# Third attention of a two-block transformer: the sink as a column of scores, the band mask inside VectorE's maximum, two table blocks moved to an earlier stage

## What was changed

The scores get one more column (at T) that holds sink / scale, so the maximum and the exponential's sum take the sink in; it is written by VectorE for t = 0 and 1 of each head, once for each of the two buffers, and stays for t = 2 to 5. The band mask is no longer added by TensorE: for t < 4 VectorE's maximum becomes an operation that adds a mask row to the scores in place and keeps the maximum. The mask grows from 128x384 to 128x1154 numbers, loaded in two transfers, and VectorE, not TensorE, waits for it. Table blocks 11 and 12 are made in the second feed-forward's output product, 13 to 15 stay in the third attention.

```diff
--- before.py
+++ after.py
@@ -950,8 +950,8 @@
     at += T * (slots - 2)
     probT = c.tmp[:, 1, :, :]
     small = c.stat[:, 0, 0:8 * slots].rearrange("p (a b) -> p a b", a=slots)
-    negated = c.stat[:, 0, 64:80]
-    mask = c.view(at, 3 * 128) if window else None
+    sunk = c.stat[:, 0, 64:80]
+    masks = (c.stat[:, 1, 0:641], c.stat[:, 0, 128:641]) if window else None
     units = []
     for i in range(rounds):
         for j in range(per):
@@ -968,15 +968,18 @@
     TP = c.P[:, 2, :]
     O = [c.P[:, 3, 0:128], c.P[:, 3, 512:640]]
     width = lambda n: 128 * len(units[n][3])
-    scores = lambda n: S[n % 2][:, T - width(n):T]
+    extra = 1 if sink is not None else 0
+    wide = lambda n: width(n) + extra
+    scores = lambda n: S[n % 2][:, T - width(n):T + extra]
     sem = {n: c.sem(f"{name}_{n}") for n in
-           ("const", "sinks", "score", "top", "negpeak", "prob", "sinkexp", "total", "inv",
+           ("const", "sinks", "sink_in", "score", "top", "negpeak", "prob", "inv",
             "unit", "turned", "probT", "o", "ocopied")}
     with nc.Block() as block:
         if window:
             @block.sync
             def _(sp):
-                sp.dma_start(mask, c.ins["window_mask"]).then_inc(sem["const"], 16)
+                sp.dma_start(masks[0], c.ins["window_mask"][:, 0:641]).then_inc(sem["const"], 16)
+                sp.dma_start(masks[1], c.ins["window_mask"][:, 641:1154]).then_inc(sem["const"], 16)
 
         @block.gpsimd
         def _(pool):
@@ -991,29 +994,21 @@
 
         @block.tensor
         def _(pe):
-            if window:
-                pe.wait_ge(sem["const"], 16)
             if rope:
                 pe.wait_ge(sem["const"], 4)
 
             def score(n):
 
                 i, j, t, tiles = units[n]
-                edges = [x for x in tiles if window and x < 4 and x != t and t < 4]
                 if n >= 2:
                     pe.wait_ge(sem["prob"], n - 1)
                 w = width(n) - CTX
                 segs = ([(LAT - w, LAT, tiles[0] * 128)] if w else []) + [(LAT, T, LAT)]
                 for a, b, key in segs:
                     last = nc.tensor.matmul(S[n % 2][:, a:b], q(i, j, t), k(i, j, key, key + b - a), start=True,
-                                            stop=rope is None and not (edges and key < LAT), skip_group_check=window)
+                                            stop=rope is None, skip_group_check=window)
                     if rope:
                         last = nc.tensor.matmul(S[n % 2][:, a:b], rope[0](i, t), rope[1][j][:, key:key + b - a], start=False, stop=True)
-                    if key < LAT:
-                        for x in edges:
-                            to, of = a + 128 * (x - tiles[0]), 128 * (x - t + 1)
-                            last = nc.tensor.matmul(S[n % 2][:, to:to + 128], c.ident[:, :], mask[:, of:of + 128], start=False,
-                                                    stop=x == edges[-1], skip_group_check=True)
                 last.then_inc(sem["score"], 1)
 
             def flip(n):
@@ -1047,16 +1042,11 @@
         def _(act):
             def exps(n):
 
-                i, j = units[n][0:2]
                 act.wait_ge(sem["negpeak"], n + 1)
                 if n >= slots:
                     act.wait_ge(sem["turned"], n - slots + 1)
-                nc.scalar.activation(prob[n % slots][:, 0:width(n)], scores(n), ACT.Exp, bias=small[:, n % slots, 1:2], scale=scale,
+                nc.scalar.activation(prob[n % slots][:, 0:wide(n)], scores(n), ACT.Exp, bias=small[:, n % slots, 1:2], scale=scale,
                                      accum_out=small[:, n % slots, 2:3]).then_inc(sem["prob"], 1)
-                if sink is not None:
-                    h = i * per + j
-                    nc.scalar.activation(small[:, n % slots, 3:4], negated[:, h:h + 1], ACT.Exp, scale=-1.0,
-                                         bias=small[:, n % slots, 1:2]).then_inc(sem["sinkexp"], 1)
 
             def copy(n):
 
@@ -1080,35 +1070,36 @@
         @block.vector
         def _(dve):
             if sink is not None:
-                nc.vector.tensor_scalar(negated, sink, -1.0, None, ALU.mult).then_inc(sem["sinks"], 1)
+                nc.vector.tensor_scalar(sunk, sink, 1.0 / scale, None, ALU.mult).then_inc(sem["sinks"], 1)
                 dve.wait_ge(sem["sinks"], 1)
 
+            if window:
+                dve.wait_ge(sem["const"], 32)
+
             def peak(n):
 
-                i, j = units[n][0:2]
+                i, j, t, _ = units[n]
                 dve.wait_ge(sem["score"], n + 1)
                 if n >= slots:
                     dve.wait_ge(sem["unit"], n - slots + 1)
-                nc.vector.reduce_max(small[:, n % slots, 0:1], scores(n), AX.X).then_inc(sem["top"], 1)
+                if sink is not None and t < 2:
+                    h = i * per + j
+                    nc.vector.tensor_copy(S[n % 2][:, T:T + 1], sunk[:, h:h + 1]).then_inc(sem["sink_in"], 1)
+                    dve.wait_ge(sem["sink_in"], 2 * h + t + 1)
+                if window and t < 4:
+                    banned = masks[1] if t == 3 else masks[0][:, 128 if t == 0 else 0:641]
+                    nc.vector.tensor_tensor_reduce(scores(n), scores(n), banned, 1.0, -3e38, ALU.add, ALU.max,
+                                                   small[:, n % slots, 0:1]).then_inc(sem["top"], 1)
+                else:
+                    nc.vector.reduce_max(small[:, n % slots, 0:1], scores(n), AX.X).then_inc(sem["top"], 1)
                 dve.wait_ge(sem["top"], n + 1)
-                if sink is not None:
-                    h = i * per + j
-                    nc.vector.tensor_scalar(small[:, n % slots, 1:2], small[:, n % slots, 0:1], -scale, negated[:, h:h + 1],
-                                            ALU.mult, ALU.min).then_inc(sem["negpeak"], 1)
-                else:
-                    nc.vector.tensor_scalar(small[:, n % slots, 1:2], small[:, n % slots, 0:1], -scale, None, ALU.mult
-                                            ).then_inc(sem["negpeak"], 1)
+                nc.vector.tensor_scalar(small[:, n % slots, 1:2], small[:, n % slots, 0:1], -scale, None, ALU.mult
+                                        ).then_inc(sem["negpeak"], 1)
 
             def finish(n):
 
                 dve.wait_ge(sem["prob"], n + 1)
-                total = small[:, n % slots, 2:3]
-                if sink is not None:
-                    dve.wait_ge(sem["sinkexp"], n + 1)
-                    total = small[:, n % slots, 5:6]
-                    nc.vector.tensor_scalar(total, small[:, n % slots, 2:3], small[:, n % slots, 3:4], None, ALU.add).then_inc(sem["total"], 1)
-                    dve.wait_ge(sem["total"], n + 1)
-                nc.vector.reciprocal(small[:, n % slots, 6:7], total).then_inc(sem["inv"], 1)
+                nc.vector.reciprocal(small[:, n % slots, 6:7], small[:, n % slots, 2:3]).then_inc(sem["inv"], 1)
 
             def keep(n):
 
@@ -3252,7 +3243,7 @@
              sums=[[area(2048 * n, 8, 256)] for n in range(4)], three=three_in_u(8))
     head = Head(c, "ln1_1", LAT, vcol("ln1_g1"), vcol("ln1_b1"), LATS)
     layer_norm(c, "ln1_1", LAT, LATS, "ln1_g1", "ln1_b1", 72, (0,), head=head)
-    feed_forward(1, (0,), LATS, hidden,
+    feed_forward(1, (0,), LATS, hidden, (None, lambda pool: s5_tables(c, pool, [area(KF * T, 7840)], 11, 13)),
                  mods=ModStream(c, "ffn_in1", 96, KF, fresh=1, hold=head.unit), head=head,
                  sums=([hidden[:, 4 * n:4 * n + 4, LAT:T] for n in range(4)], [hidden[:, 16 + 2 * n:18 + 2 * n, LAT:T] for n in range(3)]),
                  outs=([[hidden[:, 0:11, LAT:T]], [hidden[:, 11:22, LAT:T]], [hidden[:, 0:11, 256:512]], 
@@ -3273,7 +3264,7 @@
               out=lambda i, j, t: qk[:, i * 4 + j, 128 * t:128 * t + 128],
               at=24 * T, scale=ATT_SCALE,
               sink=c.vec[:, VEC_AT["sink"]:VEC_AT["sink"] + 16],
-              pool_work=lambda pool: s5_tables(c, pool, [area(21120, 7840)], 11, 16))
+              pool_work=lambda pool: s5_tables(c, pool, [area(21120, 7840)], 13, 16))
     act, vec = silu_split(qk, T // 2)
     dense_seven(c, "att_z", u, T // 2, act, sums_at(27 * T, 4, T // 2), parts_at(35 * T, T // 2), vec)
     residual("att_out", qk, 96 + 16, (2, 3), BOTH, parts=parts_in_stat(T // 2), three=three_in_u(8),
@@ -3339,7 +3330,8 @@
     out["gdn_masks"] = np.concatenate([fwd, fwd.T, 1 - fwd, 1 - fwd.T, fwd.T - 1, fwd - 1], 1)
     a, b = i[:, None], i[None, :]
     out["gdn_shift"] = np.concatenate([a == b + 1, a == b - 1], 1)
-    out["window_mask"] = np.concatenate([np.where(b >= a, 0, -1e30), np.zeros((128, 128)), np.where(b <= a, 0, -1e30)], 1)
+    before, after, open_ = np.where(b >= a, 0, -1e30), np.where(b <= a, 0, -1e30), np.zeros((128, 128))
+    out["window_mask"] = np.concatenate([before, open_, after, open_, open_, open_[:, 0:1], before, open_, open_, open_, open_[:, 0:1]], 1)
```

## The program it belongs to

```python
def softmax_with_sink(s, sink):
    sk = jnp.broadcast_to(sink[None, :, :, None, None], s.shape[:-1] + (1,))
    return jax.nn.softmax(jnp.concatenate([s, sk], -1), axis=-1)[..., :-1]
...
    def block(args):                                  # 128 query rows
        ...
        valid = ((jnp.abs(qpos[:, None] - kpos[None, :]) <= WINDOW)
                 & (kpos >= 0)[None, :] & (kpos < n_lat)[None, :])
        s_win = jnp.einsum('bqhgd,bkhd->bhgqk', qj, kj, preferred_element_type=jnp.float32) * scale
        s_win = jnp.where(valid, s_win, NEG_INF)
        s_ctx = jnp.einsum('bqhgd,bchd->bhgqc', qj, kc, preferred_element_type=jnp.float32) * scale
        pr = softmax_with_sink(jnp.concatenate([s_win, s_ctx], -1), sink_r).astype(vj.dtype)
        return (jnp.einsum('bhgqk,bkhd->bqhgd', pr[..., :n_key], vj)
                + jnp.einsum('bhgqc,bchd->bqhgd', pr[..., n_key:], vc))
...
    sc = jnp.einsum('bqhgd,bkhd->bhgqk', qc, kc, preferred_element_type=jnp.float32) * scale
    prc = softmax_with_sink(sc, sink_r).astype(vc.dtype)
    oc = jnp.einsum('bhgqk,bkhd->bqhgd', prc, vc).reshape(bsz, n_ctx, E_WIDTH)
```

## Where the time went without the edit

| what | value |
|---|---|
| median of 3 runs | 4363.01 us |
| the profiled execution's own time | 4374.75 us |
| its span in the trace | 4373.0 us |
| TensorE (PE) busy | 3922.7 us, 90% |
| VectorE (DVE) busy | 2536.2 us, 58% |
| ScalarE (ACT) busy | 1235.2 us, 28% |
| GpSimd (POOL) busy | 1214.4 us, 28% |
| mean granted TensorE clock | 0.95 |

### Profiler output for the unedited kernel

The page is one execution under the profiler, slowest core; times in us unless marked ns, Lnnn a source line. Parts: engine busy times, 40 slices in busy tenths (PEclk is TensorE's granted clock), DMA queues, the critical chain, the costliest instruction groups (busy, mean ns, idle before and its releaser), DMA issues. The chain is left out here.

```text
span 4373.0 us, 53517 instructions
## 1 busy us (share of the span) xinstructions
PE 3922.7 (90%) x19818; PEld 2826.6 (65%) x19818; DVE 2536.2 (58%) x4524; ACT 1235.2 (28%) x2638; POOL 1214.4 (28%) x1480
## 2 busy tenths in 40 slices
PE   7899899989889777898989999989999789659998
PEld 4577455555445565777878885568755456658886
DVE  6634799982379885557678734245534309823353
ACT  3145311100212474662021102128611211341112
POOL 1174299950000068820000000059600011440000
PEclk9999999999999988999999999999999899889999
DMA  4542366651121066544345422124211276783221
GB/s 172 190 115 78 118 176 187 177 166 60 36 77 58 18 195 176 116 95 165 105 157 174 147 71 76 63 65 111 89 58 53 73 259 197 231 219 117 77 87 67
DMA packets 287391, 532.69 MB, mean 122 GB/s; under 512 B 176960, under 2 KB 184000, under 8 KB 262848
## 3 DMA queue, kind: packets, MB, share of 16 engines
q1 hardware_dynamic: 215872, 343.19, 24.2%
q0 software_dynamic: 53600, 181.04, 14.0%
q10 hardware_dynamic: 17696, 5.56, 0.6%
HBM read 429.55 MB, written 100.01 MB: 121 GB/s over the span
## 5 line engine op out<-in xcount | busy, mean ns | idle before, releaser
L417 PE MATMUL P<-hu,ring 128*128 128x384 f32 (+1 forms) x2448 | 746.3, 458 | 22.2 <-PEq L171 12.1
L417 PEld LDWEIGHTS P<-hu,ring 128*128 128x128 f32 x2448 | 466.8, 191 | 277.8 <-issue 25.6
L653 PE MATMUL P<-area,ring 128*128 128x256 f32 (+1 forms) x1880 | 493.9, 419 | 48.9 <-PEq L393 27.2
L653 PEld LDWEIGHTS P<-area,ring 128*128 128x128 f32 x1880 | 362.5, 194 | 169.7 <-issue 65.3
L417 PE MATMUL P<-area,ring 128*128 128x256 f32 (+1 forms) x1584 | 442.2, 431 | 3.6 <-DVE area L544 2.8
L873 POOL TENSOR_TENSOR fold<-mod,vec 128x16 f32<-128x16 f32 (+1 forms) x5 | 1.0, 206 | 1383.9 <-SPq L852 961.6
L417 PEld LDWEIGHTS P<-area,ring 128*128 128x128 f32 x1584 | 300.5, 190 | 127.6 <-issue 5.3
L653 PE MATMUL P<-area,hu 128*128 128x256 f32 (+1 forms) x1104 | 296.7, 423 | 0.0
L653 PEld LDWEIGHTS P<-area,hu 128*128 128x128 f32 x1104 | 209.8, 190 | 77.2
L2596 DVE SCALAR_TENSOR_TENSOR area<-area 128x1024 f32<-128x1024 f32 x122 | 220.4, 1807 | 19.1 <-ACT area L2672 17.0
L1092 DVE TENSOR_REDUCE stat<-P 128x1 f32<-128x512 f32 (+1 forms) x144 | 99.4, 690 | 151.2 <-PE P L1011 93.0
(11 more groups left out here) (457 smaller groups left out, 7218.6 us busy)
## 6 DMA issues: line engine op xcount, KB each, us to landing
ring<-in_w_ffn_in SPq DMA_DIRECT2D x44, 1024.0 KB, 4.8
area<-in_w_mod SPq DMA_DIRECT2D x69, 512.0 KB, 3.4
ring<-s_c POOLq DMA_DIRECT2D x18, 1152.0 KB, 9.8
stat<-in_w_mod SPq DMA_DIRECT2D x39, 512.0 KB, 3.4
s_c<-area POOLq DMA_DIRECT2D x32, 576.0 KB, 3.4
ring<-in_w_ffn_out SPq DMA_DIRECT2D x24, 704.0 KB, 4.0
area<-s_b POOLq DMA_DIRECT2D x16, 1024.0 KB, 5.4
hu<-s_c POOLq DMA_DIRECT2D x14, 1152.0 KB, 8.9
```

What stands on the lines that cost most here:

```text
L417: last = mm(to, col(a, k), b[:, k, :], start=fresh and k == 0, stop=k == q - 1, skip_group_check=True)
L653: last = mm(to, a[:, 128 * k:128 * k + 128], b[k], start=fresh and k == 0, stop=k == q - 1, skip_group_check=True)
```

## Expected

The prediction took TensorE to bound the third attention. It summed -22 us for mask products, +4 for turns short of TensorE work, +1 for the start and +1 for the moved blocks to -16 us: 4347 us, range 4338 to 4358 us.

## Measured

Change in run time: -0.37%.

The kernel takes 4347.31 us, the median of 6 runs (4345.45 to 4351.21), against 4363.42 us before on the same chip: ratio 0.9963, 95% interval 0.9953 to 0.9973, or 16.1 us less. The profiled execution took a span of 4344.2 us. A later comparison of the same two kernels on another occasion gave 4335.08 against 4366.15 us. The medians are 31 us apart there; the ratio is 0.9944 (0.9929 to 0.9959), which is 24 us. Single executions spread over 13 us before and 15 us after, and with so wide a spread the two figures need not agree. The intervals of the two occasions overlap from 0.9953 to 0.9959.

What follows compares the result with a forecast made beforehand.

Steps and rivals of the forecast that it cites:

- TensorE sets the attention, and its 192 mask records are worth 22 us: Third attention: TensorE, busy 47.57 to 48.25 of 50 us, loses 192 mask-product records at an estimated 115 ns: 22 us less.
- 4 us are given back because some turns then have less TensorE than ScalarE work: Third attention: without mask products some turns have less TensorE work than ScalarE copy, exponential and weighing: 4 us back.
- 28 us of small exponentials on ScalarE are worth little: Third attention: removing 96 sink exponentials, 28.1 us of ScalarE, gains little while its turns stay shorter than TensorE's.
- the prediction's sum: Whole kernel: -22 +4 +1 +1 = -16 us, so 4347 us.
- The masked maximum costs about what the plain one costs: VectorE in the third attention: the fused mask and maximum costs about a same-width reduction, 825 ns for 640 columns.
- The way by which the kernel could have become slower: Third attention: fused maximum takes twice the reduction's time, 0.5 us more on 64 units, 4375 us; slower by over 0.2%: 0.06.
- The start costs 1 us more, as VectorE waits for three times the bytes: Third attention's start: VectorE waits for three times the mask bytes and TensorE stops after two units: 1 us more.
- GpSimd's five blocks end about when the attention does, so three can't hold it up: Third attention: five pool blocks, about 230 us, end about with it; three would end long before and can't delay it.
- The moved blocks cost 1 us where they go: Second feed-forward's output product: two moved blocks, about 95 us, slow VectorE by sharing with POOL; 1 us allowed.

## Looking back

### Why the prediction was right in its time and wrong in its split

The main cause of the gain: the third attention, which was held by TensorE, takes 212.2 us instead of 237.1 us (two traces of the changed kernel agree to the tenth). Of these 24.9 us the mask's move from TensorE to VectorE's maximum brings 16.7 us alone, and the sink as a column, which takes 96 small exponentials off ScalarE and 96 additions off VectorE, brings 8.2 us on top. In the other order the sink brings 6.8 us and the mask 18.1. The move of two table blocks brings nothing by itself, but without it the gain is nil: with all five blocks beside the attention the kernel took 4363.54 us against 4362.06 before.

- *TensorE sets the attention, and its 192 mask records are worth 22 us.* Right. TensorE was busy 224.8 us in the attention before and 201.2 us after, 23.6 us less; with only the mask moved it was busy 203.9 us, 20.8 us less.
- *4 us are given back because some turns then have less TensorE than ScalarE work.* Right for the mask alone: with only the mask moved, TensorE was idle for 16.8 us of the attention, before for 12.6. In the whole change it was idle for 11.3 us, so nothing was given back: the sink as a column had taken the work off ScalarE that causes it. With the exponentials put back as spare work it was idle for 15.8 us again.
- *28 us of small exponentials on ScalarE are worth little (nothing, in the sum), because ScalarE is busy only 37 to 41 of 50 us.* Wrong, and this is the step that failed. ScalarE's busy share was under TensorE's (122.03 against 143.74 of 150 us), but in this loop the engines' turns interlock: ScalarE copies the transposes out, makes the exponential and weighs, in that order, and TensorE waits for copies and weighings in single turns even where ScalarE has time to spare on average: of its waits for them in the kernel before, the two largest groups came to 6.3 and 7.7 us between 2925 and 3110 us. With the mask still on TensorE and the sink as a column the attention took 230.3 us, 6.8 us less. With the exponentials put back as spare work under the whole change it took 218.2 us, 6.0 us more. So the prediction's sum lacked some 8 us: 6 for ScalarE's exponentials, 2 that come with what VectorE did for the sink or waited for, which was not split further.
- *The masked maximum costs about what the plain one costs.* Right: 833 ns for 641 columns against 825 for 640, and a read-out of 141 ns. The way by which the kernel could have become slower, a masked maximum at twice the time, had no place. (Its price of 4375 us doesn't follow from its terms: 0.5 us on 64 units are 32 us, on top of 4347 us 4379.)
- *The start costs 1 us more, as VectorE waits for three times the bytes.* Wrong in sign, small in size. In the kernel before, the first exponential started 5.97 us after the mask's transfer was issued (2908.37 to 2914.34), in the changed one 5.15 us (2913.97 to 2919.12): the scores of two units are made meanwhile, while in the kernel before TensorE's first product waited 5.88 us, until 2910.76 us, for the mask.
- *GpSimd's five blocks end about when the attention does, so three can't hold it up.* Right, and nearer to a tie than I had seen. With five blocks beside the shorter attention, the next stage began 237.5 us after this one's start, and 9.1 us after the issue of GpSimd's last store. In the kernel before that store was issued at 3136.2 us; with the same 9.1 us GpSimd would have allowed the next stage at 3145.3, and it began at 3146.1. So GpSimd had less than 1 us to spare by this estimate. Its DRAIN record of 6.18 us fits it: it began at 3138.9 us and so ended at 3145.1. A gain in the attention needed the move.
- *The moved blocks cost 1 us where they go.* Right in kind, small in size. The output product took 135.9 us before and 136.7 to 139.2 us in the six traces with the blocks in it, 137.8 us on average, so 2 us. It happens in the first 25 us, where VectorE prepares operands that TensorE waits for, and two things do it. In order of time in the changed kernel (start, length in us, engine, line, tiles; in brackets the idle time before it and what ended that):

```profile
2491.49 1.63 DVE L742 TENSOR_TENSOR hu<-ring 128x1408 f32<-128x1408 f32 x1 [1.41 <-DMA ring<-in_w_ffn_out]
...
2497.57 4.16 DVE L725 TENSOR_TENSOR area<-area 128x2816 f32<-128x2816 f32 x1
2498.74 4.11 POOL L2073 TENSOR_TENSOR area<-area 128x512 f32<-128x512 f32 x1
...
2501.65 2.68 DVE L755 TENSOR_TENSOR hu<-hu,ring 128x1408 f32<-128x1408 f32 x1
...
2504.39 5.02 PE L653 MATMUL P<-area,hu 128*128 128x256 f32 x22 [1.23 <-DVE hu L755]
...
2508.95 1.75 DVE L725 TENSOR_TENSOR stat<-area 128x512 f32<-128x512 f32 x1
...
2510.84 1.97 PE L653 MATMUL P<-hu,ring 128*128 128x256 f32 x8 [1.43 <-DVE stat L725]
```

  The first is a transfer: the stage's first 1408 KB of weights landed 7.4 us after their issue, beside the loads of GpSimd's first block, and 5.9 us after it before, so VectorE waited 1.41 us for them. In the six traces with the blocks in this stage that wait was nothing to 1.50 us, in the two without them nothing, and the two traces with the longest one (1.41 and 1.50) have the longest output products (139.1 and 139.2). The second is VectorE's additions: that of 1408 columns takes 2.68 us beside GpSimd and took 1.62 us before, that of 2816 columns 4.16 us against 3.09. TensorE waits 1.23 and 1.43 us that it did not wait before. GpSimd pays as well: 4.11 us for 512 columns that take it 1.27 us in the attention.

The sum by the stages' rows is -24.9 + 2 = -23 us; the prediction had -16. The first comparison gave 16.1 us less (12 to 20), the second 24 us less by its ratio of 0.9944 (18 to 31). That the predicted 4347 us and the first median agree to the microsecond is thus partly luck: the later comparison fits the stages' sum better than the forecast. What made the whole kernel's gain differ between the two occasions is not settled; the attention's time did not differ.

### What to carry to other kernels

In this attention three engines hand a tile around with two buffers, and a busy share of 81% on ScalarE (122.12 of 150 us) didn't make its work free: 28.1 us put back on it cost 6.0 us (218.2 us against 212.2). So don't price such work at nothing by the shares alone: look for the bounding engine's waits for that engine, and test. With the sink's exponentials and additions gone and nothing else of the attention changed, the stage took 6.8 us less, and 5.1 us of that came out of TensorE's 12.6 us of idle time in it. That the idle time bounds such a gain elsewhere is not shown. And before shortening a stage, look for whatever else ends with it: here GpSimd's table work and what follows its last store, 237.5 us in all, would have swallowed the whole gain.

### What the runs showed of the hardware that I had not expected

- An addition with the maximum kept, in place on PSUM with one operand from SBUF, takes VectorE 833 ns for 641 columns, as long as a maximum alone (825 ns for 640), and 141 ns for a second record behind it. It takes 833 ns beside GpSimd's work and without it: in the changed kernel the mean is 833 ns up to 3050 us, while GpSimd works, and 834 ns from 3056 us on, when it has left.
- VectorE's additions with both operands in SBUF took longer beside GpSimd, by very different amounts. In the second feed-forward's output product of the changed kernel one of 1408 columns (L755) took 2.68 us where it had taken 1.62 (the four of that line 2.25 us on average, those of L767 3.48), one of 2816 columns (L725) 4.16 us after 3.09, and a short one of 256 columns onto PSUM (L775) 5.33 us in one case after 0.43. With all five blocks in the attention, so with GpSimd idle in this stage, they took 1.62, 3.09 and 0.43 us on average, as in the kernel before. Operations with one operand in PSUM kept their time beside GpSimd: the masked maximum its 833 ns, and an addition of 256 columns (L777) 428 ns on average after 432. A copy of 512 columns within SBUF, which has one operand, took 560 ns after 426, and 1375 ns in the kernel with only the table blocks moved, so these runs don't sort the cases by the number of operands alone. What the two engines wait for in each other no record shows.
- A stage whose last work was GpSimd's didn't end with it. In the kernel with all five blocks in the attention the next stage began 9.1 us after the issue of GpSimd's last store. The landing of that store is 2.3 us of it, and a DRAIN record on GpSimd's queue, from 3140.1 us, 6.18 us. The kernel before has the same 6.18 us; in the changed kernel, where GpSimd ended some 70 us before the others, the record took 3.73 us. Why it is so long no record shows.
